# Attention chunks, two gate projections and the row scaling of the norm move to other slots of a hybrid encoder layer

### Which function is being tuned?

```python
h = LN1(ALPHA * x + 0.5 * SwiGLU_1(x))               # (8192, 1024), D_FF = 2816
z = h @ w_in                                         # q | k | v | x_lru | gate_lru
attn = sink_attention(rope(q), rope(k), v)           # chunks of 64 rows, window of 128 rows before
xc = conv4(x_lru); r, i = sigmoid(xc @ w_a + b_a), sigmoid(xc @ w_x + b_x)
log_a = -8 * softplus(-lam) * r
hs = scan(a = exp(log_a), u = sqrt(1 - exp(2 * log_a)) * (i * xc))
mix = concat(attn, hs * gelu(gate_lru)) @ w_out
h = LN2(ALPHA * h + mix)
h = LN3(ALPHA * h + 0.5 * SwiGLU_2(h))
y = h + sigmoid(h @ w_ple_gate) * (p @ w_ple)        # the embedding
```

### What was edited?

Attention chunks 3 to 6 of a prompt tile start in slots b+19, 21, 23 and 25 instead of b+22, 25, 28 and 31; chunks 0 to 2 and 7 stay. Gate projections 2 and 3 go from slots b+19 and b+20 to b+25 and b+26, and the steps behind them follow, with the last of each (GGd) at b+32 and b+33. The load of the transposed input (XT), which waits for the last gate projection, goes from slot b+22 to b+27. In the norms that ScalarE and GpSimd share with VectorE, the scaling of the rows (LNx, ScalarE) and the adding of the bias (LNq, GpSimd) go behind the unit of their slot, so that the tanh of an up-projection comes ahead of the scaling. The sample's steps keep their slots.

```diff
@@ norm
         if self.shared_norm(t, ln):
             p[u + 1].append(("LNm", t, ln, s))
-            p[u + 1].append(("LNx", t, ln, s))
-            p[u + 1].append(("LNq", t, ln, s))
+            q[u + 1].append(("LNx", t, ln, s))
+            q[u + 1].append(("LNq", t, ln, s))
             u += 1
@@
-    def lru(self, t, cc, a, a1):
+    def gate_slots(self, t, cc, b):
+
+        if cc < 2 or t == self.smp:
+            g = b + (10, 11, 19, 20)[cc]
+            return g, g + 3
+        return b + 23 + cc, b + 30 + cc
+
+    def chunk_slot(self, t, c):
+
+        if t == self.smp:
+            return 24
+        if t == self.smp:
+            return 11 + 3 * c + 2 * (c > 2)
+        return (11, 14, 17, 19, 21, 23, 25, 34)[c]
+
+    def lru(self, t, cc, a, a1, g, d):
@@ lru
-        g = a1 + 6 + cc % 2
         q[g].append(("G", t, cc))
         p[g + 1].append(("GGa", t, cc))
         p[g + 2].append(("GGb", t, cc))
         q[g + 2].append(("GGc", t, cc))
-        p[g + 3].append(("GGd", t, cc))
+        p[d].append(("GGd", t, cc))
@@ mixer
-            self.lru(t, cc, a, a + 1 - cc % 2)
+            self.lru(t, cc, a, a + 1 - cc % 2, *self.gate_slots(t, cc, b))
@@ mixer
-            self.attention(t, c, b + (24 if t == self.smp else 11 + 3 * c + 2 * (c > 2)))
+            self.attention(t, c, b + self.chunk_slot(t, c))
@@ place
             if t >= 2:
-                self.pre[b - PERIOD + 22].append(("XT", t))
+                self.pre[b - PERIOD + 27].append(("XT", t))
```

### Where does the old version spend its time?

One profiled execution on the slowest core, in us unless ns is written; L12 is line 12 of the kernel. 1 busy time (PEld: TensorE's weight loads), 2 busy tenths in 40 slices (PEclk: granted clock), 3 DMA queues, 4 the chain that ended last, 5 costly groups with the idle time before them and its releaser, 6 DMA issues.

```text
span 5166.5 us, 87668 instructions; the slowest of 8 cores (5129.8 to 5166.5 us)
## 1 busy us (share of the span) xinstructions
PE 4955.8 (96%) x26064; PEld 2298.4 (44%) x26064; DVE 2987.6 (58%) x4737; ACT 1850.0 (36%) x3474; POOL 969.9 (19%) x1183
## 2 busy tenths in 40 slices
PE   7789999999999999999999999999999999999889
PEld 3334444444444444444444444444444444444434
DVE  2455456565565656556565565655656565565654
ACT  1233324343342434424344243432424334242421
POOL 1323112121211112112121111212211121121210
PEclk9897899999999999999999999999999999999999
DMA  9999678545545555444645545545455544555433
GB/s 170 203 227 179 149 191 197 186 152 155 178 145 180 150 180 158 142 160 141 200 145 158 179 118 186 165 149 182 146 171 154 186 155 144 184 149 172 133 130 102
DMA packets 299375, 846.01 MB, mean 164 GB/s; under 512 B 34896, under 2 KB 55696, under 8 KB 298928
## 3 DMA queue, kind: packets, MB, share of 16 engines
q1 hardware_dynamic: 254304, 750.22, 44.5%
q0 software_dynamic: 44624, 90.19, 12.0%
HBM read 853.44 MB, written 77.09 MB: 180 GB/s over the span
## 4 chain that ended last, share of the span: by engine, by line
PE 78%; DMA 7%; DVE 6%; issue 5%; ACT 2%; POOL 1%; SPq 0%; DVEq 0%; ACTq 0%; POOLq 0%
PE ps_all L711 21%; PE ps_all L691 19%; PE ps_all L686 19%; PE ps_all L737 6%; PE ps_all L822 4%; PE ps_all L843 4%; DMA big_bf<-ringB 3%; DMA ringB<-w_big 2%; PE ps_all L725 1%; PE ps_all L851 1%; DVE xc L1182 1%; ACT rt L980 1%; DMA small_bf<-ringS 1%; PE ps_all L791 1%; DVE sm L1149 1%
## 5 line engine op out<-in xcount | busy, mean ns | idle before, releaser
L711 PE MATMUL ps_all<-ringB,hid 128*128 128x512 bf16 x5632 | 1270.8, 384 | 37.2 <-DMA ringB<-w_big 33.3
L711 PEld LDWEIGHTS ps_all<-ringB,hid 128*128 128x128 bf16 x5632 | 547.9, 99 | 699.6 <-issue 93.2
L1068 DVE SCALAR_TENSOR_TENSOR ft<-ft,ps_all 128x512 f32<-128x512 f32 x704 | 482.3, 685 | 579.6 <-ACT ft L875 578.7
L875 ACT ACTIVATE ft<-ps_all 128x512 f32<-128x512 f32 x704 | 420.6, 597 | 964.6 <-PE ps_all L686 962.4
L691 PE MATMUL ps_all<-hf,ringB 128*128 128x512 bf16 x2816 | 678.2, 384 | 20.2 <-DVE ft L1068 20.2
L691 PE MATMUL ps_all<-xh,ringB 128*128 128x512 bf16 x2816 | 665.3, 379 | 26.8 <-DVE ft L1068 26.8
L686 PE MATMUL ps_all<-xh,ringB 128*128 128x512 bf16 x2816 | 668.7, 380 | 20.8 <-DMA ringB<-w_big 20.8
L686 PE MATMUL ps_all<-hf,ringB 128*128 128x512 bf16 x2816 | 681.6, 386 | 0.0
L1044 DVE SCALAR_TENSOR_TENSOR h<-h,ps_all 128x512 f32<-128x512 f32 x384 | 263.5, 686 | 705.7 <-PE ps_all L711 625.1
L1071 DVE TENSOR_TENSOR hid<-ft,ps_all 128x512 bf16<-128x512 f32 x704 | 484.3, 688 | 184.2 <-PE ps_all L691 139.3
L691 PEld LDWEIGHTS ps_all<-hf,ringB 128*128 128x128 bf16 x2816 | 277.2, 99 | 367.4 <-issue 64.6
(11 more groups left out here) (164 smaller groups left out, 4741.1 us busy)
## 6 DMA issues: line engine op xcount, KB each, us to landing
ringB<-big_bf SPq DMA_DIRECT2D x913, 512.0 KB, 4.2
ringS<-small_bf SPq DMA_DIRECT2D x512, 256.0 KB, 4.5
ringB<-w_big POOLq DMA_DIRECT2D x111, 512.0 KB, 17.0
h<-x SPq DMA_DIRECT2D x64, 512.0 KB, 5.7
big_bf<-ringB SPq DMA_DIRECT2D x64, 512.0 KB, 14.5
y<-h SPq DMA_DIRECT2D x64, 512.0 KB, 5.9
xh<-xt POOLq DMA_DIRECT2D x15, 1024.0 KB, 12.8
ringB<-big_bf SPq DMA_DIRECT2D x56, 256.0 KB, 4.7
```

What stands on the lines that cost most here:

```text
L711: op = pe.matmul(o, hd[:, f, s * 128:s * 128 + nt], big_slot(e)[:, (f % 4) * 512:(f % 4 + 1) * 512], start=f == 0, stop=f == NF - 1)
L875: act.activation(o, psum[i % NBANK_B][:, 0:width(t)], AF.Tanh, scale=0.5).then_inc(S["FUt"], 1)
L1068: dve.scalar_tensor_tensor(f, f, 1.0, go, ALU.add, ALU.mult).then_inc(S["evac"], 1)
```

### How long did it take before?

| | before |
|---|---|
| time, median of 3 | 5171.56 us (5155.28 to 5504.11) |
| the profiled execution's own time | 5168.07 us |
| its span, slowest core | 5166.5 us (cores 5129.8 to 5166.5) |
| granted clock, cores 0 to 3, 4 to 7 | 0.980 to 0.982, 0.986 to 0.987 |
| PE busy (matmuls) | 4955.8 us, 96% |
| DVE, ACT, POOL busy | 2987.6 us (58%), 1850.0 us (36%), 969.9 us (19%) |
| chain that ended last | PE 78%, DMA 7%, DVE 6%, issue 5% |

### What did the forecast say?

TensorE was taken to bound the kernel, busy 4955.8 of 5166.5 us. 5171.6 - 18 + 14 + 6 = 5174, called 5170 us as waits partly cover each other; range 5142 to 5210 in 8 cases of 10.

### What happened to the run time?

The kernel now needs 0.95% more time.

The changed kernel takes 5210.4 us (median; 5171.6 before); the ratio is 1.0095 with a 95% interval of 1.0076 to 1.0113. The change costs about 1%.

What follows compares the result with a forecast made beforehand.

Steps and rivals of the forecast that it cites:

- The third term: Slots 20 and 21: VectorE about 4.6 us against 4.3 of TensorE, costing perhaps 0.4 us a tile, 6 us in all.
- The gain at the norm: Where the embedding norm meets the attention chunks: waits shrink by 1.3 us a tile, 18 us in 14 tiles.
- A side remark: Gate-bank waits of the up-projections, 31.7 us: a good half at the embedding norm, the rest at the unchanged first norm.
- The input load: Input tile load: 12.3 us from issue to first use, landing 12.8 median; about 1 us new wait a tile, 14 us.
- the late input: Input landing 18 us after issue or later in every tile: some 7.5 us with lowered clock, 14 tiles ending at 5275 us.
- The rival that the missing gate projections: Follow-up's rival, slots 20 to 22 or input: wait over 2 us stays, period above 306 us; no chance given.
- the rival that there is simply too much work in the two slots: Follow-up's rival, slots 20 and 21: 1.5 us return as another wait, period 305 us or more; no chance given.

### Why was the prediction wrong?

It said 5170 us, no change, from three terms: 18 us won at the embedding norm, 14 us lost at the input load, 6 us lost in slots 20 and 21. The kernel became 0.95% slower (0.76% to 1.13%), 5210 us. The third term was mis-sized, by a factor of more than ten: 5.2 us a tile (0.94 + 2.57 us of waits and 1.7 us of lower clock) in place of 0.4. The main cause is that attention chunk 3, moved to slot 19 of the 60 of a tile, has two scans of the recurrence ahead of its steps on VectorE, so that TensorE waits 2.57 us for it and runs at 1.2 GHz behind the wait.

**What bounds the kernel: right, with one omission.** The prediction said that TensorE bounds the kernel and that only its waits can be won or lost. On core 5 its matmuls were busy for 4921 of 5140 us before and 4952 of 5207 after. The 31 us more of busy time are the same matmuls at the lower clock, which the sum had no term for; the rest is waiting.

**The gain at the norm: right in place and mechanism, if anything too small.** It was put at 1.3 us a tile, from taking three chunks out of the embedding norm's slots and putting the row scaling behind the tanh. On core 5 the waits there came to 1.43 + 0.66 + 0.28 = 2.37 us in an ordinary tile before and to between 0 and 1.13 us after, a gain of 1.2 to 2.4 us. It takes both parts: with only the scaling behind the tanh the period of a tile fell by 0.4 us (303.7 to 303.3), and taking only that part out of the changed kernel cost 1.3 us (307.5 to 308.8). A side remark missed: the rest of the bank waits was said to stand at the first norm. In the tile looked at it is one wait of 0.25 us in slot 16, and others stand in the tiles with sample rows.

**The input load: about right.** Fourteen us were expected, because the load may be issued only after the last gate projection and then has about 12.3 us until its first use. The changed kernel waits for the input in 2 to 6 tiles of a core, 4.2 to 11.4 us in all between 600 and 4900 us; the landing took 11.1 to 12.0 us in the median of the cores and up to 20.4. Behind the waits of 2.31, 3.78 and 4.21 us on core 5 the granted clock was 0.50 to 0.64, which adds to this. Some of these waits stand in the profile under another name (rows of the timeline, and the landing of this load):

```profile
1504.63 1.00 POOL L1320 DMA_DIRECT2D xh<-xt  x1 [0.26 <-issue]
1517.28 1.89 PE L700 MATMUL ps_all<-xh,ringB 128*128 128x512 bf16 x8 [0.83 <-DVE h L1058]
DMA to landing us min/median/max: 12.3/12.3/12.3
```

The load landed at 1516.93, and the matmul began 0.35 us later. In the waits that the profile puts down to the load the same distance is 0.3 to 0.4 us, so this wait of 0.83 us is one for the input too and not for VectorE.

**Slots 20 and 21: the step that failed.** The prediction weighed VectorE's work in one of these slots, 4.6 us, against TensorE's 4.3, and called the loss 0.4 us a tile. It took the sum and not the chain. Attention chunk 3 starts in slot 19. VectorE does a scan (0.68 + 1.28 us) ahead of the chunk's maximum in slot 20, and another ahead of its normalisation in slot 21, and TensorE needs that result at the end of slot 21. Ahead of this, ScalarE loads two activation tables of 1.28 us around its square root, and VectorE stands idle for 2.70 us until the next tanh. The same table loads and the same 2.71 us of idle time are in the kernel before, where chunk 3 came later. No run shows how much of the wait this idle time makes. TensorE waited 2.57 us for chunk 3 in nearly every tile, plus 0.94 us at the bank of an up-projection.

**What was left out: the clock.** After each of the ten waits of 2.57 us on core 5 the granted clock was at 1.2 GHz for most of the next 4 us, and in the tile measured 22 matmuls took 6.61 us where 22 others take 4.92: another 1.69 us. The prediction named a lowered clock only for the late input.

The books of an ordinary tile close with this. Waits rose from 2.62 us (0.25, 1.43, 0.66, 0.28) to 4.60 (0.25, 0.95, 2.57, and 0.83 for the input, in one tile of core 5), which is 2.0 us, and the clock cost 1.7; the period rose by 3.8 us, from 303.7 to 307.5. Over 13 periods the loss is 58 us; the end of the kernel gave 4.6 us back. Four of these periods carry sample rows and lost 25 of the 58 us, 6.3 us each, for which the prediction had no term. Part of that is a bank wait of 4.95 us in one of them, 1.95 before; the rest of it was not taken apart.

**What shows the cause.** With nothing changed but VectorE's order, the scans of slots 20 and 21 behind the chunk's steps, the wait fell from 2.57 to 0.46 us, the clock stayed at 1.00 in the six tiles looked at, and the period fell from 307.5 to 304.1 us: 3.4 of the 3.8 us. The one time was 5153.3 us, beside 5146.7 and 5152.3 of the kernel before, and over all 13 periods 41 of the 58 us came back. The same order in all slots fell to 305.3 us only, as moving the early scans opened a wait of 1.45 us there. The rival that the missing gate projections (3.4 us of TensorE work gone ahead of slot 21) make the loss by themselves fell as well: with chunk 3 put in slot 22 and the projections still late, no wait of slots 20 to 22 was over 0.31 us. In that run the chunks collided with the norm instead, and the period was 306.1 us. How much of the 2.57 us the two projections would have hidden in their old slots was not measured.

Part of the rival that there is simply too much work in the two slots stays true: 1.0 us a tile is left at the bank in slot 21 in either order. With the 0.46 us still waited for chunk 3 it uses up the gain at the norm: in the tile looked at, the waits with the repaired order add up to 2.37 us, against 2.62 in the kernel before. So even that order only reaches the kernel before.

### What carries over to other kernels?

When steps of a side chain are pushed closer together, follow the chain through each engine's order, slot by slot, up to the matmul that needs its end; a comparison of busy time per slot gave 0.4 us here where the slots cost 3.5 us of waits and 1.7 us of clock, of which the order alone made 2.1 and 1.7. Look for what each engine does ahead of the chain's step in program order, and for table loads just before it. A wait of TensorE of a few us may bring a stretch of lower clock with it, here 1.7 us behind 2.57, and a change of order alone is the cheapest test of whether a slot is too full or merely in the wrong order.

### What did the runs show of the hardware?

The granted clock fell behind all ten waits of 2.57 us on core 5 of the changed kernel. It does not follow from the length alone: behind the one of 2.94 us it stayed at 1.00, and behind a wait of 2.69 us that both kernels have it stayed at 1.00 before and fell (0.56 in the mean of 3.9 us) after. Behind two waits of 1.50 and 1.29 us with 0.6 us of work between them it fell in six tiles of nine; behind single waits of 1.43 us, and of 1.01 us followed by 0.46 us, it stayed at 1.00 in the tiles looked at.

VectorE's operation of the norm, two SBUF inputs of 128x1024 floats, took 1.28 us alone and more when GpSimd's bias addition was under way as it began:

```profile
1507.64 1.28 DVE L1121 SCALAR_TENSOR_TENSOR h<-h,stats,g 128x1024 f32<-128x1024 f32 x1
...
1510.99 2.34 POOL L1357 TENSOR_TENSOR h<-h,b 128x1024 f32<-128x1024 f32 x1
...
1512.31 2.11 DVE L1121 SCALAR_TENSOR_TENSOR h<-h,stats,g 128x1024 f32<-128x1024 f32 x1 [0.25 <-DVE h L1058]
```

The second one ends at 1514.42, that is 1.09 us after GpSimd's end at 1513.33, and the next two of this norm end 1.09 and 1.08 us after GpSimd's: it looks as if each had to let GpSimd finish. Its mean over the kernel went from 1369 ns before to 2287 ns after. The Trainium skill, page SBUF — State Buffer, section "SBUF: two separate sides", states that VectorE and GpSimd share a port pair as an exclusive lock that the one that starts first, a VectorE operation with two SBUF inputs or a GpSimd operation that reads SBUF, holds for its whole instruction. These rows agree. In ordinary tiles it cost no time that shows, as the run that brought the operation back to 1490 ns was slower; in one tile with sample rows such operations of 3.34 and 3.21 us stand ahead of a 4.95 us wait of TensorE, which was 2.50 us with the norm's order put back.

The table loads of ScalarE took 1283 ns each, 69 in the kernel, 34 of them ahead of a square root, before and after. The Trainium skill, page ScalarE: Activation LUTs, section "What ACT_TABLE_LOAD costs", gives the same 1283 ns for one load. It adds a drain of about 1380 ns to each switch; the rows of the changed kernel show no gap of that size, as the square root begins 1.30 us after its load began and the next load right at its end (2403.28 + 1.06 us, next load 2404.35).
